# The first shift as a bias of the projections, and the loads and keys in another order

### What does this kernel compute?

```python
def trunk_layer(x, mods, l, ...):
    shift1, scale1, gate1, shift2, scale2, gate2 = mods      # silu(c) @ mod_w + mod_b
    h = rmsnorm(x, g_pre_mix[l]) * (1.0 + scale1) + shift1
    z = h @ w_in[l]
    q, k, v, lx, lg = jnp.split(z, ...)                      # 512, 128, 128, 512, 512 columns
    attn = latent_attention(rope_2d(q), rope_2d(k), v, ctx_k, ctx_v, attn_sink[l])
    xc = centred_conv(lx, conv_w[l], conv_b[l])
    a_f, u_f = rglru_coeffs(xc, ...); a_b, u_b = rglru_coeffs(xc, ...)
    hs_f, hl_f = lru_scan(a_f, u_f, h0_f, reverse=False)
    hs_b, hl_b = lru_scan(a_b, u_b, h0_b, reverse=True)
    lru = (hs_f + hs_b).astype(x.dtype) * jax.nn.gelu(lg)
    mix = jnp.concatenate([attn, lru], axis=-1) @ w_out[l]
    x = x + gate1 * rmsnorm(mix, g_post_mix[l])
    h2 = rmsnorm(x, g_pre_mlp[l]) * (1.0 + scale2) + shift2
    f = jnp.square(jax.nn.relu(h2 @ mlp_w_up[l])) @ mlp_w_down[l]
    return x + gate2 * rmsnorm(f, g_post_mlp[l]), k, v, jnp.stack([hl_f, hl_b], axis=1)
```

### What does the change do?

hT is written as x * scale alone, so it needs only pieces 2 and 3, which are loaded first. The weights of lx follow, then pieces 0 and 1. The product of the shift with each weight matrix is worked out by TensorE: as columns (BIAS) for lx and lg, added by ScalarE as it evicts, and as a row (ROWB) for keys, values and queries, added by one more matmul with a row of ones in each tile. The shift is held as a rounded part and a remainder. On TensorE the order is lx, the two key tiles, kv, gates, the first queries, lg with the other queries; six banks serve the tiles in turn, and banks 6 and 7 hold the bias products. Loads of x, rope tables and piece 5 move in the queues as shown.

```diff
-MOD_BUF = [0, 1, 2, 3, 4, 5, 6, 7, 5, 6, 7, 5]
-MODW_USE = [1, 1, 1, 1, 1, 1, 1, 1, 2, 2, 2, 3]
+MOD_BUF = [4, 8, 0, 1, 5, 4, 6, 7, 5, 6, 7, 5]
+MODW_USE = [1, 1, 1, 1, 1, 2, 1, 1, 2, 2, 2, 3]
+
+ROPE = [(0, 0), (1, 0)] + [(th, jj) for th in range(2) for jj in range(1, 5)]
 MB_IDX = {4: 0, 5: 1, 10: 2, 11: 3}
...
 MOD_AT = {2: 4, 4: 5, 20: 6, 26: 7, 34: 8, 40: 9, 48: 10, 54: 11}
-PRE = [("lx", n) for n in range(4)] + [("rp", j) for j in range(5)] + [("kv", t) for t in range(8)] + [("gate", n) for n in range(8)]
+PRE = [("lx", n) for n in range(4)] + [("rp", j) for j in range(2)] + [("kv", t) for t in range(8)] + [("gate", n) for n in range(8)] + [("rp", j) for j in range(2, 5)]
 for _m in range(8):
...
...
 S_BANK = [0, 1, 2, 5]
-BANK = {use: k % 8 for k, use in enumerate(PRE)}
+BANK = {use: (k + 2) % 6 for k, use in enumerate(PRE)}
 BANK.update({use: 6 + k % 2 for k, use in enumerate(GEN)})
-BEFORE = {b: a for a, b in zip(PRE, PRE[8:])}
+BEFORE = {b: a for a, b in zip(PRE, PRE[6:])}
 BEFORE.update({b: a for a, b in zip(GEN, GEN[2:])})
...
...
         modc2 = sb("modc2", [128, 24], F32)
+        BIAS = sb("bias", [128, 8], F32)
         MBR0 = sb("MBR", [128, 512], F32)
...
...
         STG23 = STG[:, 2:4, :].bitcast(BF16).rearrange("p a n -> p (a n)")
-        MODW = [carve(XB, i * 8192, 8192, BF16) for i in range(4)] + [RDH[0], A32, A48, carve(XB, 48320, 8192, BF16)]
+        MODW = [carve(XB, i * 8192, 8192, BF16) for i in range(4)] + [RDH[0], A32, A48, carve(XB, 48320, 8192, BF16), RDH[1]]
+        ROWB = carve(XA, 58368, 1536, BF16)
+        ONES = carve(XA, 59904, 1024, BF16)
+        SHB = HB[:, 1, :].rearrange("p (k n) -> p k n", k=8)
         hT = RC
...
...
         d_masks, d_gatew, d_wkv, d_wq, d_wlx, d_wlg, d_wout, d_cv, d_ck = (sem(n) for n in ("d_masks", "d_gatew", "d_wkv", "d_wq", "d_wlx", "d_wlg", "d_wout", "d_cv", "d_ck"))
-        d_modw, d_gb, d_mbr = sems("d_modw", 8), sem("d_gb"), sems("d_mbr", 2)
+        d_modw, d_gb, d_mbr = sems("d_modw", 9), sem("d_gb"), sems("d_mbr", 2)
         d_xa, d_kvo, d_xe, d_x1s = sems("d_xa", 2), sem("d_kvo"), sems("d_xe", 2), sems("d_x1s", 8)
...
         d_nst = sem("d_nst")
+        sh_ok, b_mm, bias_ok, ones_ok = (sem(n) for n in ("sh_ok", "b_mm", "bias_ok", "ones_ok"))
         silu_ok, silub_ok, gemc_ok, modc_ok, gemv_ok, modadd, mod_ok = (sem(n) for n in ("silu_ok", "silub_ok", "gemc_ok", "modc_ok", "gemv_ok", "modadd", "mod_ok"))
...
         def pe_gemc(pe, n):
-            pe.wait_ge(d_modw[n], 16)
-            wt = MODW[n].rearrange("p (k n) -> p k n", k=8)
+            pe.wait_ge(d_modw[MOD_BUF[n]], 16)
+            wt = MODW[MOD_BUF[n]].rearrange("p (k n) -> p k n", k=8)
             for j in range(4):
...
...
             ins.then_inc(done, 1)
+        def pe_bias_cols(pe, wt, b, col):
+
+            for m in range(4):
+                for k in range(8):
+                    ins = pe.matmul(bank(b)[:, col + 2 * m:col + 2 * m + 2], lhsT=wt[:, k, m * 128:(m + 1) * 128], rhs=SHB[:, k, 63:65], start=k == 0, stop=k == 7)
+            ins.then_inc(b_mm, 1)
+
+        def pe_bias_row(pe, wt, b, n):
+
+            for k in range(8):
+                ins = pe.matmul(bank(b)[:, 0:n], lhsT=SHB[:, k, :], rhs=wt[:, k, 0:n], start=k == 0, stop=k == 7)
+            ins.then_inc(b_mm, 1)
+
         def pe_rp(pe, j):
-            th, jj = j // 5, j % 5
-            b = BANK[("rp", j)]
+            th, jj = ROPE[j]
+            out = bank(BANK[("rp", j)])
+            wt, col, row = (wkv, 0, 0) if jj == 0 else (wq, (jj - 1) * 128, 256 + (jj - 1) * 128)
             pe_before(pe, ("rp", j))
-            if jj == 0:
-                pe_proj(pe, bank(b), wkv, 0, th, rp_mm)
-            else:
-                pe_proj(pe, bank(b), wq, (jj - 1) * 128, th, rp_mm)
+            for k in range(8):
+                pe.matmul(out, lhsT=wt[:, k, col:col + 128], rhs=hT[:, k, th * 512:(th + 1) * 512], start=k == 0, stop=False)
+            pe.wait_ge(bias_ok, 2 if jj == 0 else 3)
+            pe.matmul(out, lhsT=ROWB[:, row:row + 128], rhs=ONES, start=False, stop=True).then_inc(rp_mm, 1)
         def pe_lx(pe, c, th):
...
...
             pe.wait_ge(kctx_ok, 2)
-            for n in range(4):
+            for n in (2, 3):
                 pe_gemc(pe, n)
...
                 pe_xT(pe, q)
-            pe.wait_ge(a_hTa, 8)
-            pe.wait_ge(a_hTd, 8)
+            pe.wait_ge(a_hTa, 4)
+            pe.wait_ge(a_hTd, 5)
             pe.wait_ge(d_wlx, 16)
             for n in range(4):
+                if n == 1:
+                    pe.wait_ge(a_hTa, 8)
+                    pe.wait_ge(a_hTd, 8)
                 pe_lx(pe, n // 2, n % 2)
+            for n in (0, 1):
+                pe_gemc(pe, n)
+            pe.wait_ge(sh_ok, 3)
+            pe_bias_cols(pe, wlx, 7, 16)
             pe.wait_ge(d_wkv, 16)
-            pe.wait_ge(d_wq, 16)
-            for j in range(5):
+            pe_bias_row(pe, wkv, 6, 256)
+            pe.wait_ge(ones_ok, 1)
+            for j in range(2):
                 pe_rp(pe, j)
...
                 for k in range(8):
-                    ins = pe.matmul(bank(BANK[("kv", t)])[:, 0:256], lhsT=hT[:, k, t * 128:(t + 1) * 128], rhs=wkv[:, k, 0:256], start=k == 0, stop=k == 7)
-                ins.then_inc(kv_mm, 1)
+                    pe.matmul(bank(BANK[("kv", t)])[:, 0:256], lhsT=hT[:, k, t * 128:(t + 1) * 128], rhs=wkv[:, k, 0:256], start=k == 0, stop=False)
+                pe.matmul(bank(BANK[("kv", t)])[:, 0:256], lhsT=ONES[:, 0:128], rhs=ROWB[:, 0:256], start=False, stop=True).then_inc(kv_mm, 1)
+            pe.wait_ge(d_wq, 16)
+            pe.wait_ge(bias_ok, 1)
+            pe_bias_row(pe, wq, 7, 512)
             pe.wait_ge(d_gatew, 16)
...
                 pe_gates(pe, 0, r)
+            for j in range(2, 5):
+                pe_rp(pe, j)
             pe.wait_ge(d_wlg, 16)
+            pe_bias_cols(pe, wlg, 6, 0)
             for m in range(8):
...
...
                 act.wait_ge(conv, 3 * (c - 1))
-            act.activation(out=LXB[c % 2][:, 2 * th:2 * th + 2, 2:258], in_=bank(BANK[("lx", 2 * c + th)]).rearrange("p (s n) -> p s n", s=2), func=AF.Copy).then_inc(lx_cp, 1)
+            act.activation(out=LXB[c % 2][:, 2 * th:2 * th + 2, 2:258], in_=bank(BANK[("lx", 2 * c + th)]).rearrange("p (s n) -> p s n", s=2), func=AF.Identity, bias=BIAS[:, c:c + 1]).then_inc(lx_cp, 1)
         def act_xcb(act, c):
...
...
                 act.activation(out=stat[:, 2 * t + 1:2 * t + 2], in_=stat[:, 2 * t + 1:2 * t + 2], func=AF.Exp, scale=-0.5).then_inc(a_rstd, 1)
-            act.wait_ge(modc_ok, 3)
+            act.wait_ge(modc_ok, 2)
             for q in range(0, 16, 2):
...
                 act.wait_ge(a_tr, q + 1)
-                act.activation(out=hT[:, k, g * 512:(g + 1) * 512], in_=bank(q % 7), func=AF.Identity, scale=modc[:, 8 + k:9 + k], bias=modc[:, k:k + 1]).then_inc(a_hTa, 1)
-
-            act.wait_ge(gemc_ok, 4)
+                act.activation(out=hT[:, k, g * 512:(g + 1) * 512], in_=bank(q % 7), func=AF.Copy, scale=modc[:, 8 + k:9 + k]).then_inc(a_hTa, 1)
+
+            act.wait_ge(gemc_ok, 2)
             act.wait_ge(vec_ok, 2)
+            act.wait_ge(bias_ok, 1)
             for n in range(4):
                 act_lxcp(act, n // 2, n % 2)
-            act_xcb(act, 0)
             act.wait_ge(vones_ok, 1)
             for t in range(NTT):
+                if t == 4:
+                    act_xcb(act, 0)
                 act.wait_ge(kv_mm, t + 1)
...
...
                 act_lru(act, 0, r)
+            act.wait_ge(bias_ok, 4)
             for m in range(8):
                 act.wait_ge(lg_mm, m + 1)
-                act.activation(out=GLG[:, m // 2, (m % 2) * 512:(m % 2) * 512 + 512], in_=bank(BANK[("lg", m)]), func=AF.Gelu).then_inc(glg_ok, 1)
+                act.activation(out=GLG[:, m // 2, (m % 2) * 512:(m % 2) * 512 + 512], in_=bank(BANK[("lg", m)]), func=AF.Gelu, bias=BIAS[:, 4 + m // 2:5 + m // 2]).then_inc(glg_ok, 1)
             act.wait_ge(d_sinks, 16)
...
...
                 if t in MIXC_AT:
-                    act.wait_ge(gemv_ok, 1)
+                    act.wait_ge(gemv_ok, 2)
                     act_mixc(act, MIXC_AT[t])
...
...
         def dve_rope(dve, j):
-            th = j // 5
+            th = ROPE[j][0]
             b = BANK[("rp", j)]
...
...
             dve.memset(V[:, :, :, 64:65].rearrange("p b g n -> p (b g) n"), 1.0).then_inc(vones_ok, 1)
+            dve.memset(ONES, 1.0).then_inc(ones_ok, 1)
             for t in range(NTT):
...
...
             dve.tensor_scalar(out=vecs[:, V_HBR:V_HBR + 16], in0=vecs[:, V_BR:V_BR + 16], scalar1=0.5, scalar2=None, op0=ALU.mult).then_inc(vec_ok, 1)
-            dve.wait_ge(gemc_ok, 4)
-            dve.tensor_tensor(out=modc[:, 0:8], in0=bank(7)[:, 0:8], in1=vecs[:, V_MB:V_MB + 8], op=ALU.add).then_inc(modc_ok, 1)
+            dve.wait_ge(gemc_ok, 2)
```

(41 more changed lines are left out.)

### Where does the old version spend its time?

How to read it: one execution, slowest core, us unless ns; L and a number is a source line. 1 busy time by engine, 2 the same in 40 slices (tenths; PEclk the granted TensorE clock), 3 DMA queues, 4 the chain that set the end, 5 groups by cost and what they waited for, 6 DMA issues and landing times.

```text
span 493.5 us, 6799 instructions; the slowest of 8 cores (488.7 to 493.5 us)
## 1 busy us (share of the span) xinstructions
PE 397.8 (81%) x2315; PEld 197.2 (40%) x2315; DVE 219.3 (44%) x304; ACT 214.1 (43%) x404; POOL 80.5 (16%) x76
## 2 busy tenths in 40 slices
PE   0231599988657587686988999999998999999995
PEld 0221547333224243343453644444443444444442
DVE  0320429997865863833877533334442101222222
ACT  4720323865877969743875433333331110011111
POOL 0240017795405121040001001010000000000000
PEclk9975599999859658659999999999999999999999
DMA  7999999800699995432999900999902022222121
GB/s 183 315 154 171 163 194 170 182 1 2 102 167 178 239 198 101 86 59 48 298 198 220 184 21 0 157 161 166 195 6 85 1 85 86 86 86 83 47 84 43
DMA packets 14097, 61.76 MB, mean 125 GB/s; under 512 B 2384, under 2 KB 4976, under 8 KB 9456
## 3 DMA queue, kind: packets, MB, share of 16 engines
q0 software_dynamic: 5728, 35.88, 44.0%
q1 hardware_dynamic: 8336, 25.45, 15.8%
HBM read 87.75 MB, written 9.45 MB: 197 GB/s over the span
## 4 chain that ended last, share of the span: by engine, by line
PE 67%; DMA 10%; ACT 9%; issue 6%; DVE 4%; POOL 3%; SPq 0%; ACTq 0%; DVEq 0%; POOLq 0%
PE ps L531 22%; PE ps L516 22%; DMA XB<-mod_w_p 6%; PE ps L319 6%; DMA RF<-x_p 3%; PE ps L394 3%; PE ps L357 2%; PE ps L363 1%; PE ps L377 1%; PE ps L435 1%; ACT RF L542 1%; PE ps L275 1%; ACT XB L569 1%; PE ps L314 1%; PE ps L347 1%
## 5 line engine op out<-in xcount | busy, mean ns | idle before, releaser
L531 PE MATMUL ps<-XB,XA 128*128 128x512 bf16 x512 | 110.7, 379 | 1.9 <-DVE XA L908 1.9
L531 PEld LDWEIGHTS ps<-XB,XA 128*128 128x128 bf16 x512 | 50.0, 98 | 62.5 <-issue 2.4
L908 DVE TENSOR_TENSOR XA<-STG 128x512 bf16<-128x512 f32 x64 | 44.2, 692 | 64.5 <-ACT STG L691 64.5
L691 ACT ACTIVATE STG<-ps 128x512 f32<-128x512 f32 x64 | 38.1, 598 | 69.5 <-PE ps L516 68.7
L516 PE MATMUL ps<-RC,RD 128*128 128x512 bf16 x256 | 55.6, 379 | 0.0
L319 PE MATMUL ps<-RC,XA 128*128 128x512 bf16 x208 | 46.1, 379 | 4.7 <-ACT XB L643 1.8
L918 DVE SCALAR_TENSOR_TENSOR STG<-ps,stat,RF 128x1024 f32<-128x1024 f32 x7 | 9.0, 1284 | 83.5 <-ACT stat L715 83.5
L711 ACT ACTIVATE STG<-ps 128x1024 bf16<-128x1024 f32 x7 | 7.2, 1025 | 87.9 <-PE ps L531 87.9
L357 PE MATMUL ps<-XA,XB 64*128 64x512 bf16 x76 | 19.3, 502 | 24.1 <-ACT RF L542 15.4
L516 PEld LDWEIGHTS ps<-RC,RD 128*128 128x128 bf16 x256 | 25.1, 98 | 30.2
L319 PEld LDWEIGHTS ps<-RC,XA 128*128 128x128 bf16 x208 | 20.0, 98 | 29.3 <-issue 6.3
(11 more groups left out here) (184 smaller groups left out, 595.8 us busy)
## 6 DMA issues: line engine op xcount, KB each, us to landing
XB<-w_down_p POOLq DMA_DIRECT2D x8, 1024.0 KB, 22.2
XB<-mod_w_p POOLq DMA_DIRECT2D x6, 1024.0 KB, 20.9
XA<-mod_w_p POOLq DMA_DIRECT2D x5, 1024.0 KB, 19.6
RD<-w_up_p POOLq DMA_DIRECT2D x4, 1024.0 KB, 18.0
STG<-x_scratch SPq DMA_DIRECT2D x8, 512.0 KB, 3.3
y<-STG SPq DMA_DIRECT2D x7, 512.0 KB, 2.6
STG<-x_p SPq DMA_DIRECT2D x1, 2048.0 KB, 11.1
RF<-x_p SPq DMA_DIRECT2D x1, 2048.0 KB, 17.2
```

Source lines behind the costliest of these rows:

```text
L531: ins = pe.matmul(PS[t % 4][:, hf * 512:(hf + 1) * 512], lhsT=actT[:, c, t * 128:(t + 1) * 128], rhs=wdn[:, c, hf * 512:(hf + 1) * 512], s ...
L691: act.activation(out=RL[n % 4], in_=bank(n % 4 if n < 12 else n % 8), func=AF.Relu).then_inc(f_relu, 1)
L908: dve.tensor_tensor(out=actT[:, c, th * 512:th * 512 + 512], in0=rl, in1=rl, op=ALU.mult).then_inc(f_act, 1)
```

### How fast was the old version?

| | us |
|---|---|
| median of 3 runs | 495.0 (494.99 to 495.5) |
| profiled execution, span of its slowest core (core 7) | 493.5 |
| spans of all cores | 488.7 to 493.5 |
| PE busy | 397.8 (81%) |
| DVE busy | 219.3 (44%) |
| ACT busy | 214.1 (43%) |
| POOL busy | 80.5 (16%) |

### What was predicted before the run?

It took DMA to bound the changed part until 53 us, then TensorE without a gap from 63.8 us until attention. 495.0 + 3.5 for two tiles behind the Gelu, less some 0.5, gave 498.0 us, range 493.5 to 502.0.

### Did it help?

Run time went up by 1.5%.

The changed kernel took 502.96 us (median of 4 runs, 501.7 to 504.3), the kernel before 495.25 us (median of 4). The ratio is 1.0151, with a 95% interval of 1.0123 to 1.0179; the medians are 7.7 us apart. The prediction was 498.0 us with a range to 502.0, so the direction was right and the size, 3.0 us, was under half of what came.

A forecast was written before the change was run, and what follows sets the result against it.

The forecast's parts named there:

- this wait and the two more tiles behind it: TensorE before attention: with six banks the fourth gate tile waits for the first Gelu; one gate and one query tile more follow.
- the step that failed: Pricing of the Gelu wait: two more tiles, 3.5 us, come after 105 us, so attention starts near 119 us.
- 0.5 us for earlier convolutions: Deduction from the summed time: convolutions that start earlier save some 0.5 us.
- the rival: Convolutions 3 to 5 us earlier bring squares and Gelu forward 5 us; attention near 114 us, 493.3 us; faster by over 0.2%: 0.22.
- the lx tiles leave the path: TensorE before the shift: the four lx tiles, 7 us, can run early, and nothing else leaves the path.
- added work on TensorE uses this up: TensorE before attention: 47 us of work from 61 us on, against 45 us from 63.8 us, so the gain is gone.
- The landing of the shift: Loads: the shift lands behind the recurrent weights, near 60 us.

### Why the direction was right and the size too small

**The main cause.** The changed kernel is slower because TensorE stands still for the first Gelu before its fourth gate tile, with seven tiles still to do. With eight banks in turn it stood still before the fifth, with five to do. Six banks alone in the kernel before cost 9.8 us (ratio 1.0197), where about a third of the later start of attention came ahead of this wait; the changed kernel with banks for two more tiles of its tail took 495.6 to 496.5 us in four runs with no interval, beside medians of 495.2 and 495.6 us of the kernel before. With six banks kept and VectorE's two squares moved ahead of two rotations, so that the Gelu came early enough for no tile to wait, the kernel took 496.7 us. The forecast named this wait and the two more tiles behind it, and that step was right.

**The size, and the step that failed.** The forecast priced the wait at two tiles more behind an unchanged Gelu: 3.5 us, attention at 119 us. That term was mis-sized: it came to 6.8 us on core 7, the core it was read from, where attention starts at 122.3 us. The Gelu was indeed unchanged on this core (104.28 us before, 104.05 after). But from the tile that waited to the end of the last tile, TensorE took 8.8 us before and 15.1 us after, 6.3 us more. The sixteen matmuls are 3.5 us of this, and two one-row matmuls 0.4 us. The other 2.4 us are the clock: the first tile after the wait took 3.57 us and the second 2.65 us, where each took 1.89 us otherwise (the first took 2.75 to 3.57 us on all eight cores). TensorE had been idle for 4.5 us, and not for 1.8 us as before. The table by stage of core 7, kernel after and then kernel before (length, busy us and instructions of TensorE, its weight loads, VectorE, ScalarE and GpSimd, then the granted clock, DMA share and GB/s):

```profile
104.00:110.00 6.00, 5.12 (x13) 1.90 (x14) 0.00 (x0) 2.58 (x5) 1.46 (x2) 0.52 0.00 0
```

```profile
104.00:110.00 6.00, 4.97 (x24) 2.29 (x25) 5.23 (x7) 2.94 (x6) 5.71 (x4) 1.00 0.00 1
```

The clock of 104 to 110 us was 0.52 after the change, near the lower level of 1.2 GHz, and 1.00 before, 2.4 GHz. The Trainium skill, page "TensorE: Matmul & The Clock Gate", Part 1, says that the throttled state is the default and that activity lifts it; the row of 0.52 behind the idle time agrees. I priced the two tiles at the clock of busy stretches and left out what a longer wait does to the clock. The last 0.5 us comes behind TensorE: attention waits 2.35 us for GpSimd's last rotation, where it waited 1.87 us. In all attention starts 6.6 us later on core 7.

Two smaller terms missed as well. The forecast took off 0.5 us for earlier convolutions, and this did not come, as said below of the rival. And it read core 7 alone, whose projections started last in the kernel before (63.75 us, 61.3 on the middle core). On the middle core the first Gelu was not unchanged: it came 1.3 us later (102.0 us before, 103.2 after), and attention started 8 us later, not 6.6.

**The slowest core.** Cores 4 and 5 of the profiled execution had a granted clock of 0.83 from 62 to 98 us, where no tile waits for as much as 1 us, and from 86 us on a tile took 2.10 us there from its start to the next one's, not 1.73. They started attention at 125.5 and 125.0 us and ended last, at 502.8 and 502.6 us, with the other six at 494.9 to 498.8 us. This adds to the time of that run. It is not what makes the change slower: the other runs took 501.7 to 503.1 us with a mean clock of at least 0.91 on every core, and the six other cores also start attention 6.4 to 9.8 us later than before. Why these two cores had it was not tried.

**The early start that gained nothing.** The forecast said that the lx tiles leave the path and that added work on TensorE uses this up. The first half is right: the tiles ran at 43 to 50 us. The second half was right in its sum and only in part in its reason. With banks given back for two more tiles, attention starts at 114.8 to 114.9 us on the middle core, not earlier than the 113.4 us of before, so the 7 us of early tiles bring nothing. On core 7 TensorE's main work then starts 3.0 us earlier (60.75 us, 63.75 before). Up to the end of its last tile it is busy for 49.3 us in place of 47.2, which is the 2 us more that the forecast had, though 1.3 us of it is the first key tile at a granted clock of 0.58 (3.15 us in place of 1.89) and so no added work. Its waits grew from 2.9 to 3.9 us, which the forecast did not have. The new wait is of 1.57 us, for a bank held by the second key rotation, which stands in VectorE's queue behind the convolution.

With the eighteen one-row matmuls taken out of that kernel as well (3.1 us, the shift of keys, values and queries left out) attention still starts at 114.5 us on the middle core, and the kernel took 495.9 us. On core 0 the wait for the second key rotation grew from 1.57 to 2.33 us and that for the first Gelu from 0.83 to 1.26 us. This does not yet show that the chain through VectorE and ScalarE is as long as TensorE's work, since the same edit made the first key tile wait for VectorE's bias row, so that the first rotation started about 1 us later after the landing of the key weights, and three cores ran the tiles behind the longer wait in 4.4 us in place of 2.8. What the matmuls cost by themselves, and what a shorter chain through VectorE would give, was not tried.

**The landing of the shift.** It was put near 60 us and came at 55.8 us: the loads wait for the first half of x alone and are issued from 13.9 us on, in place of 21.2. It changed nothing: what released TensorE at 60 us was the landing of the key and value weights, which the forecast had not named.

**The rival.** The forecast's way to a faster kernel was that earlier convolutions bring the squares and the Gelu forward by 5 us. The exponentials did come earlier, done at 88.5 us in place of 97.9, but the squares stayed at 98.1 us (97.7 before), behind two rotations in VectorE's program. With the squares moved ahead of these rotations, six banks kept, the Gelu came at 96.8 us on the slowest core, where it had come at 103.1 us on the same core, and the time was 496.7 us, ratio 1.0019 with an interval of 0.9998 to 1.0039. So the input was early and the program order kept it from being used; and with it used, the kernel is level with the one before, not faster.

### What carries over to other kernels?

Buffers that go round in turn are a distance: with fewer of them a tile waits for the reader of a tile that is closer ahead of it. Before taking two away, look along the order for a reader that stands behind another engine's work, and count how much of the producer's work would then stand behind the wait. Price that work at the clock that the engine has after the idle time, and not at that of the busy stretch. And when an input comes earlier, move what uses it earlier in its engine's program too; left in place behind work of another chain it starts when it did before.

### What was not expected of the hardware?

```profile
core 4: us, PE busy (x) PEld busy (x) DVE busy (x) ACT busy (x) POOL busy (x), PEclk, DMA share, GB/s
...
86.00:98.00 12.00, 12.00 (x76) 5.49 (x75) 4.12 (x11) 2.07 (x2) 9.05 (x8) 0.81 0.83 155
```

```profile
core 7: us, PE busy (x) PEld busy (x) DVE busy (x) ACT busy (x) POOL busy (x), PEclk, DMA share, GB/s
...
86.00:98.00 12.00, 12.00 (x85) 5.93 (x84) 5.22 (x14) 2.50 (x3) 10.08 (x8) 1.00 0.67 134
```

The Trainium skill, page "TensorE: Matmul & The Clock Gate", Part 1, tells of a peak-current limit that takes a whole die to 13/16 of the clock. The 0.81 is that ratio, 13/16 being 0.8125. But here two cores of the die had it and two did not, and the measurement decides.
